# A two-layer streaming encoder on one core: the order of work around the six norms, and a lag of 1 instead of 4 in the first pair of each projection

**Profile.** How to read it: one execution, slowest core, us unless ns; L and a number is a source line. 1 busy time by engine, 2 the same in 40 slices (tenths; PEclk the granted TensorE clock), 3 DMA queues, 4 the chain that set the end, 5 groups by cost and what they waited for, 6 DMA issues and landing times.

```text
span 2691.2 us, 47164 instructions
## 1 busy us (share of the span) xinstructions
PE 2576.1 (96%) x17912; PEld 2424.8 (90%) x17912; DVE 1664.7 (62%) x2953; ACT 1156.9 (43%) x2209; POOL 360.9 (13%) x406
## 2 busy tenths in 40 slices
PE   7999999999988999999999999999998899999998
PEld 7999999998556999999999999997785698999997
DVE  5566666211656676666676666763866568666675
ACT  4344443322643444444454444434245526444453
POOL 3000000333411300000010000003147321000000
PEclk9999999999999899999989999998999999999998
DMA  3323222233475222222212232221130621222221
GB/s 103 114 94 115 92 88 62 61 110 90 146 267 186 82 83 77 65 87 87 85 42 95 79 94 82 72 67 46 40 111 11 158 63 55 87 82 91 79 83 51
DMA packets 260220, 241.02 MB, mean 90 GB/s; under 512 B 13520, under 2 KB 234944, under 8 KB 260032
## 3 DMA queue, kind: packets, MB, share of 16 engines
q1 hardware_dynamic: 260032, 238.47, 28.4%
HBM read 223.46 MB, written 14.98 MB: 89 GB/s over the span
## 4 chain that ended last, share of the span: by engine, by line
PE 89%; issue 3%; ACT 2%; DVE 2%; POOL 2%; DMA 1%; SPq 0%; DVEq 0%; ACTq 0%; POOLq 0%
PE ps L1808 37%; PE ps L1818 23%; PE ps L1711 13%; PE ps L1778 2%; PE ps L1756 2%; PE ps L1903 2%; PE ps L1893 1%; PE ps L1721 1%; PE ps L1916 1%; PE ps L1946 1%; PE ps L1763 1%; PE ps L1960 1%; PE ps L1867 1%; PE ps L1997 1%; POOL wl L742 1%
## 5 line engine op out<-in xcount | busy, mean ns | idle before, releaser
L1808 PE MATMUL ps<-xbh,wh 128*128 128x320 f32 x1280 | 395.4, 309 | 14.6 <-issue 14.6
L1808 PE MATMUL ps<-xbl,wh 128*128 128x320 f32 x1280 | 394.8, 308 | 0.0
L1808 PE MATMUL ps<-xbh,wl 128*128 128x320 f32 x1280 | 394.5, 308 | 0.0
L1808 PE MATMUL ps<-xbl,whx 128*128 128x320 f32 x960 | 296.9, 309 | 0.0
L1808 PE MATMUL ps<-xbh,wlx 128*128 128x320 f32 x960 | 296.7, 309 | 0.0
L1808 PE MATMUL ps<-xbh,whx 128*128 128x320 f32 x960 | 296.7, 309 | 0.0
L742 POOL TENSOR_TENSOR wl<-raw,wh 128x1024 fp32r<-128x1024 f32 x56 | 141.1, 2520 | 1141.9 <-ACT wh L883 1141.9
L1372 DVE SCALAR_TENSOR_TENSOR xres<-xres,ps 128x640 f32<-128x640 f32 x160 | 131.3, 821 | 247.0 <-PE ps L1818 247.0
L1808 PEld LDWEIGHTS ps<-xbh,wh 128*128 128x128 f32 x1280 | 241.0, 188 | 16.0 <-issue 15.8
L1808 PEld LDWEIGHTS ps<-xbl,wh 128*128 128x128 f32 x1280 | 240.9, 188 | 0.0
L1808 PEld LDWEIGHTS ps<-xbh,wl 128*128 128x128 f32 x1280 | 240.9, 188 | 0.0
(11 more groups left out here) (324 smaller groups left out, 5739.1 us busy)
## 6 DMA issues: line engine op xcount, KB each, us to landing
raw<-in_ffn_w_gate SPq DMA_DIRECT2D x44, 1024.0 KB, 5.3
raw<-in_ffn_w_up SPq DMA_DIRECT2D x44, 1024.0 KB, 5.3
raw<-in_ffn_w_down SPq DMA_DIRECT2D x64, 512.0 KB, 3.4
a_kc<-in_cache_a_k SPq DMA_DIRECT2D x16, 1024.0 KB, 5.4
a_vc<-in_cache_a_v SPq DMA_DIRECT2D x16, 1024.0 KB, 5.1
raw<-in_ffn_w_down SPq DMA_DIRECT2D x16, 768.0 KB, 4.3
raw<-in_a_w_in SPq DMA_DIRECT2D x24, 512.0 KB, 3.7
raw<-in_b_w_in SPq DMA_DIRECT2D x16, 512.0 KB, 3.7
```

Source lines behind the costliest of these rows:

```text
L1808: mm = nc.tensor.matmul(ps[:, bank, 0:TH], w[:, k, :], xb[:, x, k, :], start=starts and k == 0 and i == 0, stop=k == KH - 1 and i == 2, sk ...
```

**Starting point.**

| what | value |
|---|---|
| median of 3 runs | 2691.49 us |
| the profiled execution's own time | 2693.22 us |
| its span in the profile | 2691.2 us |
| mean granted TensorE clock in it | 0.975 of full speed |
| PE busy | 2576.1 us, 96% of the span |
| DVE, ACT, POOL busy | 1664.7, 1156.9, 360.9 us |
| PE's share of the chain that ended last | 89% |
| "issue", ACT, DVE, POOL in that chain | 3%, 2%, 2%, 2% |

**Reference program.**

```python
def layer_norm(x, g, b):
    xf = x.astype(jnp.float32)
    mu = jnp.mean(xf, axis=-1, keepdims=True)
    var = jnp.mean(jnp.square(xf - mu), axis=-1, keepdims=True)
    y = (xf - mu) * lax.rsqrt(var + LN_EPS) * g.astype(jnp.float32) + b.astype(jnp.float32)
...
def half_ffn_block(x, wg, wu, wd, g, b):
    return layer_norm(ALPHA * x + 0.5 * swiglu(x, wg, wu, wd), g, b)
...
        xp = half_ffn_block(xp, *ffn1)
...
        xp = layer_norm(ALPHA * xp + yp, ln_g[layer, 1], ln_b[layer, 1])   # yp: the mixer's output
...
        xp = half_ffn_block(xp, *ffn2)
```

**Patch.** It sets `LAG` to 1 in `first_pair` and lets PE wait for the weights of buffer 1 only when its first product is due. ACT runs a root of one column right behind the last square of each norm, so that its table of functions is loaded there. In the three norms that are followed by a feed-forward block, ACT makes the high parts 5 and 6 behind the real root instead of ahead of it, and DVE makes the low part 3 between the third and the fourth scaled chunk and the low parts 4 to 6 behind the last one, instead of around the two diagonals. For the first weights of both input projections, POOL makes the low part of buffer 1 only when both diagonals of the norm are done.

```diff
--- before.py
+++ after.py
@@ -51,7 +51,7 @@
     NK = PAST + NT
     KT_ = PAST // P
     CH = 64
-    LAG = 4
+    LAG = 1
     ALPHA = 4.0 ** 0.25
     EPS = 1e-5
     SEL_P = min(256, SEQ // 4)
@@ -173,6 +173,7 @@
         nat = sb("nat", [P, 2, T])
         big = sb("big", [P, 8, T])
         mx = sb("mx", [P, 2])
+        warm = sb("warm", [P, 1])
         rsum = sb("rsum", [P, 2])
         rinv = sb("rinv", [P, 2])
         zsum, qsum = big[:, 0, :], big[:, 1, :]
@@ -829,8 +830,9 @@
 
             x_low_blocks(0)
             constants_b()
-            for s in range(2):
-                split_low(s, a_in, KD)
+            split_low(0, a_in, KD)
+            pool.wait_ge(diag_done, 2)
+            split_low(1, a_in, KD)
             x_low(KD)
             steps(a_in, A_IN, KD, None)
             zero_buffers(0)
@@ -847,8 +849,9 @@
             steps(a_out, A_OUT, KD, None)
             x_low_blocks(2 * KD)
             x_low_blocks(3 * KD)
-            for s in range(2):
-                split_low(s, b_in, KD)
+            split_low(0, b_in, KD)
+            pool.wait_ge(diag_done, 2 * 4)
+            split_low(1, b_in, KD)
             x_low(4 * KD)
 
             pool.wait_ge(f_mm, 3 * OPS)
@@ -900,8 +903,12 @@
                 high(f, 1)
                 high(f, 2)
                 square_of(base + DOWN - 1, DOWN - 1, 1, norm)
-                for q in range(3, RING):
-                    high(f, q)
+                root_table()
+                high(f, 3)
+                high(f, 4)
+
+            def root_table():
+                nc.scalar.activation(warm[:], eps[:], ACT.Sqrt)
 
             def high(f, q):
                 a, x, j = operand[q]
@@ -1014,6 +1021,8 @@
 
             def to_project(f, n):
                 def finish(d):
+                    if d == KD - 1:
+                        root_table()
                     if d >= KD - 2:
                         s = d - (KD - 2)
                         act.wait_ge(f_mm, OPS * f + OPS - 1 + s)
@@ -1026,13 +1035,17 @@
                         for q in range(3):
                             high(f, q)
                     if d == KD - 1:
-                        for q in range(3, RING):
-                            high(f, q)
+                        root_table()
+                        high(f, 3)
+                        high(f, 4)
                 return finish
 
-            def norm(L, last=False, split=False):
+            def norm(L, last=False, split=None):
                 act.wait_ge(var_done, L + 1)
                 nc.scalar.activation(std[:], var[:], ACT.Sqrt, bias=eps[:, 0:1]).then_inc(std_done, 1)
+                if split:
+                    high(split, 5)
+                    high(split, 6)
                 for k in range(KD):
                     act.wait_ge(scaled, L * KD + k + 1)
                     g, b = (t[:, L * KD + k:L * KD + k + 1] for t in (g_t, b_t))
@@ -1152,9 +1165,9 @@
                 to_stage(i + (a_in + A_Q), i)
             attention(0)
             down(a_out, 1, 1)
-            norm(1, split=True)
+            norm(1, split=1)
             ffn(1, to_ffn(2))
-            norm(2, split=True)
+            norm(2, split=2)
             ffn(2, to_project(2, b_in))
             norm(3)
 
@@ -1194,8 +1207,8 @@
                 nc.scalar.activation(b_v[:, :, s * P:(s + 1) * P], turned(s), ACT.Copy).then_inc(nat_taken[s], 1)
             attention(1)
             down(b_out, 4, 3)
-            norm(4, split=True)
-            ffn(3, lambda d: None)
+            norm(4, split=3)
+            ffn(3, lambda d: root_table() if d == KD - 1 else None)
             norm(5, last=True)
 
 
@@ -1397,9 +1410,6 @@
                 dve.wait_ge(mean_copied, L + 1)
                 nc.vector.tensor_tensor(mean2[:], mean[:], mean[:], ALU.mult).then_inc(m2_done, 1)
                 on_diagonals(0, mean)
-                if split:
-                    low(split, 3)
-                    low(split, 4)
                 dve.wait_ge(m2_done, L + 1)
                 dve.wait_ge(msq_done, L + 1)
                 nc.vector.tensor_tensor(var[:], ps[:, 7, 0:TT], mean2[:], ALU.subtract).then_inc(var_done, 1)
@@ -1407,9 +1417,6 @@
                 nc.vector.reciprocal(rstd[:], std[:]).then_inc(rstd_done, 1)
                 dve.wait_ge(rstd_done, L + 1)
                 on_diagonals(1, rstd)
-                if split:
-                    low(split, 5)
-                    low(split, 6)
                 dve.wait_ge(spread, 2 * L + 1)
                 for k in range(KD + 1):
                     if k < KD:
@@ -1422,6 +1429,11 @@
                             dve.wait_ge(x_ready, (L + 1) * KD + k - 2)
                         nc.vector.tensor_tensor(sq[:, (k - 1) % 2, :], xres[:, k - 1, :], spread_ps[1],
                                                 ALU.mult).then_inc(scaled, 1)
+                        if split and k == 3:
+                            low(split, 3)
+                if split:
+                    for q in range(KH, RING):
+                        low(split, q)
                 if last or split:
                     return
                 base = (L + 1) * KD
@@ -1723,8 +1735,8 @@
                     if last:
                         mm.then_inc(mm_done[s], 1)
 
+                pe.wait_ge(w_lo[0], n + 2)
                 for s in range(2):
-                    pe.wait_ge(w_lo[s], n + 2)
                     pe.wait_ge(out_taken[s], n + 1)
                 for t in range(KD + LAG):
                     if t < KD:
@@ -1733,6 +1745,8 @@
                     if 1 <= t <= KD:
                         pe.wait_ge(low, base + t)
                         products(0, [(wh[0], xl)], t - 1, t == KD)
+                    if t == LAG:
+                        pe.wait_ge(w_lo[1], n + 2)
                     if t >= LAG:
                         products(1, [(wh[1], xh), (wl[1], xh), (wh[1], xl)], t - LAG, t == KD + LAG - 1)
```

**Predicted.** Around the norms and first pairs PE was taken to lack released inputs, not work. Output projections +5.3, input projections -0.8 and norms -0.6 summed to +3.9 us, so 2695.4 us, range 2689.5 to 2700.0.

**After the run.** The edit hardly moved the run time (+0.46%).

The changed kernel took 2705.36 us (median of 6 runs, 2702.21 to 2709.66) against 2691.14 us (6 runs, 2689.04 to 2695.71) of the kernel before: a ratio of 1.0046, 95% interval 1.0033 to 1.0058. It is slower, by 12.4 us by the ratio and 14.2 us by the medians. The profiled execution has a span of 2703.4 us at a mean granted TensorE clock of 0.973 (before: 2691.2 us at 0.975).

A forecast was written before the change was run, and what follows sets the result against it.

The forecast's parts named there:

- The output projections lose 2.7 us each, 5.3 in all, by the later release: Output first pairs: 18 products moved ahead of buffer 0's release delay it by 2.7 us, PE idles; +5.3 us in all.
- The input projections gain 0.4 us each: Input first pairs: moving POOL's split starts them about 1.9 us earlier, nearly paying for 18 products; -0.8 us in all.
- The three norms ahead of a feed-forward block gain 0.6 us in all: Those norms: the second spread, not the root, sets the first scaled chunk; only some 0.5 us in norm 2, -0.6 in all.
- The last norm gains nothing: Last norm: no gain from the change, so no term in the sum.
- Everything behind it moves along: Behind the two output first pairs: all later work shifts by the later release, +2.7 us twice, +5.3 in all.
- The rival that was named: First pairs: arriving chunks bind, 1.9 us per input projection, about 1.2 per norm gained, lag free; 2684 us (faster side: 0.12).

**Why the prediction was wrong, with the mechanism of the waits right.**

The forecast was 2695.4 us, with a range to 2700.0; the kernel took 2705.4 us, against 2691.1 before.

**The main cause is the lag of 1.** It makes TensorE do 18 more products (2.7 us) ahead of buffer 0's release, and leaves 6 instead of 24 to fill the 4.3 us in which the next weights are split. Its waits for GpSimd's low part grew from 2.0 to 12.4 us over the four first pairs. With the lag alone put back to 4, they were 2.0 us again, the span fell from 2703.4 to 2686.2 us, and the ratio to the kernel before from 1.0046 to 0.9982. With the lag of 1 alone in the kernel before, the ratio was 1.0063. The 17.2 us between the two spans are made of two nearly equal parts: 9.7 us in the four first pairs, and 9.8 us in unchanged stretches behind them that ran at a lower clock; the rest was 2.3 us longer with the lag at 4.

- *The output projections lose 2.7 us each, 5.3 in all, by the later release*: right for the first pairs themselves. From the first product to the next pair they grew by 2.6 and 3.3 us.
- *The input projections gain 0.4 us each*: right in size, -0.7 and -0.7 us, each with its norm. What the lag takes there is seen with the lag back at 4: these stretches fell from 72.2 to 70.4 and from 72.1 to 70.4 us. So the rest of the change gave 2.3 to 2.5 us each, most of it by the first diagonal (in norm 0 it took 0.82 instead of 3.00 us once GpSimd's split was moved, and the first product behind that norm came 2.3 us earlier), and the lag took 1.7 us of it back.
- *The three norms ahead of a feed-forward block gain 0.6 us in all*: mis-sized. The stretches of norms 1 and 2 with their first gate products gained 2.0 and 1.7 us, that of norm 4 0.5 us (2.0 us longer in the sum, of which the three pairs ahead of it are 2.5). The two spreads of the statistics were priced at what they had taken before, at least 4.5 us for both, as if no clock could change. In norm 2 from 1363.5 to 1366.0 us the granted clock was 0.50 before and 0.70 after, and the first spread took 1.54 us; the first gate product came 0.9 us earlier for it, and the gate products at a higher clock gave the other 0.8 us. As the norms' clock differs from kernel to kernel, these gains do too: with the lag back at 4 the three stretches gained 0.5, 1.4 and 0.5 us.
- *The last norm gains nothing*: right, the end was 0.1 us later.
- **The step that failed: "Everything behind it moves along", which takes the stretches behind for a fixed length.** Unchanged work behind the first pairs got longer, at a lower granted clock: the indexer by 3.8 us (clock 0.85 to 0.79), the attention behind it by 3.4 (0.98 to 0.95), the three pairs behind the second output first pair by 2.5 (1.00 to 0.94), and 132 products in each of the second and third feed-forward blocks by 1.4 (1.00 to 0.92). That is 12.5 us, as much as the kernel lost in all; the waits themselves were paid for by the norms. With the lag back at 4, the indexer, the attention and the three pairs were 4.4, 2.9 and 2.5 us shorter again, so their loss went with the lag; the 2.8 us of the feed-forward blocks do not.

What is shown of this loss: the pairs lose their clock by the idle time ahead of them. With the lag at 4 and GpSimd's low part made twice, so that TensorE waited about 3 us behind each first pair, all four stretches behind ran at 0.94 to 0.96 and lost 1.5 us each; with 18 useless products in the place of a wait, they ran at 1.00. The wait doesn't always do it: in the changed kernel one stretch of four lost clock, with the lag of 1 alone three. Over all kernels the stretch behind lost clock after 9 of 14 waits of 2.7 to 3.7 us, and after none of 14 waits of 0.8 us or less.

The indexer is another matter. Its loss comes with a longer first pair ahead of it, idle or not: 48.9 to 49.0 us at 0.79 in all five kernels where that pair had a lag of 1, a doubled split or 18 more products, 45.2 and 44.5 us at 0.85 and 0.89 in the two with a plain lag of 4. The attention behind it follows the same line: 159.0 to 160.4 us in the five, 157.0 and 157.5 in the two. Each of these is a single profiled execution; one kernel's times differ by several us between executions (2688.4 to 2704.1 in 20 of the kernel before, at mean clocks of 0.971 to 0.977), so the coincidence is no proof. Why the low clock lasts longer there is open.

The 1.4 us in the feed-forward blocks are neither the lag's nor the norms': with the lag back at 4 the 132 products of the second block took 21.16 us too, and with the lag of 1 alone, in the norms of the kernel before, 21.14. These products stand behind 2.9 to 4.4 us without work for TensorE in every kernel; of 21 such stretches (the last three feed-forward blocks of seven kernels) 15 took 20.9 to 21.2 us, the other six 19.7 to 19.8. What decides between the two is open as well.

The rival that was named, first pairs bound by arriving chunks so that the lag costs nothing, is refuted for the lag by the 12.4 us of waits. Its other half, that the earlier start in both input projections comes through, held: with the lag back at 4 they gained 2.3 and 2.5 us, where it had 1.9.

**What to carry to other kernels.**

Count what the tensor engine still has to do behind a release that others wait for: those products are the cover of the next weights' preparation, and work moved ahead of the release is paid for in idle time. Here, in an output projection, 24 products of 0.148 us covered a copy and a split of 4.3 us but for 0.8 us, and 6 left 3.4 us open. Price an idle time on TensorE at more than its length, and look at the granted clock of the stretches behind it before calling them unchanged. Of a change in several parts, run the parts alone: here one gained 0.18% (0.03 to 0.33), the other cost 0.6% (0.4 to 0.8).

**What the runs showed of the hardware that was not expected.**

Granted clock is not a property of the work in a stretch alone. The same 288 products took 42.5 us at 1.00 and 43.8 to 45.2 us at 0.93 to 0.97, and the lower clock was seen only where TensorE had stood idle for some 3 us just before. The same 157 instructions of the indexer took 44.5 us at 0.89, 45.2 at 0.85 and 48.9 at 0.79, and a longer idle time was not needed for it: it took 48.86 us also where TensorE did 2.64 us of additional products in each first pair, the last of them some 33 us ahead, and waited no longer than before. Whether these products are the reason is not shown.

A spread of a statistic, four matmuls of the same size, took 1.54 us in norm 2 once the clock there was higher, and 2.50 us right behind it at the lower one. The first spread's stretch before and after, and the second one's after (columns as in the other stretches; the clock is the third number from the end):

```profile
1363.50:1366.00 2.50, 2.50 (x6) 1.17 (x6) 1.89 (x6) 1.33 (x2) 0.00 (x0) 0.50 0.42 99
...
1363.50:1366.00 2.50, 2.16 (x7) 1.29 (x7) 1.83 (x5) 1.80 (x5) 0.00 (x0) 0.70 0.00 0
1365.40:1367.90 2.50, 2.50 (x4) 1.17 (x4) 1.41 (x2) 0.00 (x0) 0.00 (x0) 0.50 0.00 0
```
